# A ring of 20 weight slots instead of 18, and six norms' sums of squares added up on VectorE

### What is the reference?

```python
def rmsnorm(x, g):
    xf = x.astype(jnp.float32)
    y = xf * lax.rsqrt(jnp.mean(xf * xf, axis=-1, keepdims=True) + NORM_EPS)
    return (y * g.astype(jnp.float32)).astype(x.dtype)

        # per layer i, latent stream (context the same unless i is last):
        x_lat = x_lat + m_lat[2] * rmsnorm(y_lat, norm_g[i, 1])
        x_lat = x_lat + m_lat[5] * rmsnorm(ffn(modulate(x_lat, norm_g[i, 2], m_lat[3], m_lat[4])), norm_g[i, 3])
```

### Which lines change?

The ring gets two more slots, in a new tile `spare_reset` of 4096 columns, which also takes in the 512 columns of `chunk_reset`. The room comes from `dynamic_dma_scratch_size=2048` where the program is made. The two new slots are the first two of the ring, and SP fills them (units 0 and 1 of item 0) as soon as it comes to the first chunk of `rw_o` and the last prefix sums have run, ahead of the wait for the end of the scan.

For norms 1, 3, 4, 5, 6 and 7, DVE adds up the squares of tiles 0 to 6 in `rstd` (`fold`), and PE multiplies by ones only that sum and tile 7 (`stat_folded`).

```diff
-UNIT_SLOT, UNIT_RING = 2 * D, 18
+UNIT_SLOT, UNIT_RING = 2 * D, 20
...
-        chunk_reset = sb("chunk_reset", TOK)
+        spare = sb("spare_reset", 2 * UNIT_SLOT)
+        chunk_reset = spare[:, 2 * UNIT_SLOT - TOK:2 * UNIT_SLOT]
...
-            places = [at(off, UNIT_SLOT) for off in (0, 17664, 19712, 25856, 27904)]
+            places = [spare[:, UNIT_SLOT * i:UNIT_SLOT * i + UNIT_SLOT] for i in range(2)]
+            places += [at(off, UNIT_SLOT) for off in (0, 17664, 19712, 25856, 27904)]
...
-        AFTER_GATE, AFTER_W_O, AFTER_TURN, AFTER_RES = 7, 8, 14, 16
+        BEFORE_W_O, AFTER_GATE, AFTER_W_O, AFTER_TURN, AFTER_RES = 2, 9, 10, 16, 18
...
+        def fold_sum(n, width):
+
+            return rstd[:, SEG:SEG + width] if n == 4 else rstd[:, 0:width]
...
             for cid, src in enumerate(chunks):
+                if cid == first["rw_o"]:
+                    sp.wait_ge(S["sums"], 4 * SC)
+                    for u in range(BEFORE_W_O):
+                        sp.dma_start(unit_view("gate", u, u), gu[0, P * u:P * u + P, 0:LT_COLS]).then_inc(unit_in[u], 16)
                 if cid >= RING:
                     sp.wait_ge(*frees[cid - RING])
...
                 for place, (kind, u) in enumerate(LT_NEED if n in LIGHT else NEED):
+                    if UNITS * n + place < BEFORE_W_O:
+                        continue
...
+            def stat_folded(n, width, bank=7):
+
+                pe.wait_ge(S["sq_used"], KT * n - 1)
+                T.matmul(ps[bank][:, 0:width], ones[:, :], fold_sum(n, width), start=True, stop=False)
+                pe.wait_ge(S["sq_ready"], KT * n)
+                T.matmul(ps[bank][:, 0:width], ones[:, :], sq[:, TOK:TOK + width],
+                         start=False, stop=True).then_inc(S["sq_used"], 1)
...
-            project(first["gla_o"], Y1, TOK, 4, lambda n: stat(1, n - 2, TOK) if n >= 2 else None,
-                    lambda k: pe.wait_ge(S["fn_done"], k + 1))
-            stat(1, 6, TOK)
-            stat(1, 7, TOK)
+            project(first["gla_o"], Y1, TOK, 4, None, lambda k: pe.wait_ge(S["fn_done"], k + 1))
+            stat_folded(1, TOK)
...
-                        if half and i in (1, 3):
-                            stat(3 + i // 2, j, SEG, 0)
-                        if half and i == last and j >= 3:
-                            stat(5, j - 3, SEG, 0)
+                        if half and (i, j) in ((1, 4), (3, KT - 1)):
+                            stat_folded(3 + i // 2, SEG, 0)
...
-            for k in range(5, KT):
-                stat(5, k, SEG, 0)
+            stat_folded(5, SEG, 0)
...
-                            if sg == 0 and hid is AL and d == 1:
-                                stat(6, p, SEG)
+                    if sg == 0 and hid is AL:
+                        stat_folded(6, SEG)
...
-                    if 2 * i + j >= 2:
-                        stat(7, 2 * i + j - 2, SEG)
...
-            stat(7, 6, SEG)
-            stat(7, 7, SEG)
+            stat_folded(7, SEG)
...
+            def fold(n, k, width):
+
+                dve.wait_ge(S["sq_ready"], KT * (n - 1) + k + 1)
+                total = fold_sum(n, width)
+                if k > 1:
+                    dve.wait_ge(S["sq_used"], KT * (n - 1) + k)
+                Vv.tensor_tensor(total, total if k > 1 else sq[:, 0:width], sq[:, (k % 2) * TOK:(k % 2) * TOK + width],
+                                 ALU.add).then_inc(S["sq_used"], 1 if k > 1 else 2)
...  # in post_half, after each scaled tile:
+                    if sg == 0 and k >= 2:
+                        fold(4, k - 1, SEG)
...  # ahead of post(1), of post_half(0), of post_half(1), after mix j = 2, and ahead of post(7):
+            for k in range(1, KT - 1):
+                fold(1, k, TOK)      # norm 3, 5, 6, 7 alike, with SEG
...
-    nc = bacc.Bacc("TRN2", target_bir_lowering=False, num_devices=1)
+    nc = bacc.Bacc("TRN2", target_bir_lowering=False, num_devices=1, dynamic_dma_scratch_size=2048)
```

More of the change, by code:

```diff
@@ L277, in hybrid_backbone @@
         GW2A, GW2B = at(4096, D), at(5120, D)
-        HEAD_SUM = chunk_reset[:, 0:HP * 2 * HP].rearrange("p (a b) -> p a b", a=HP)
+        HEAD_SUM = chunk_reset[:, TOK - HP * 2 * HP:TOK].rearrange("p (a b) -> p a b", a=HP)
         HEAD_SPREAD = at(6144, HP, P)
@@ L533, in hybrid_backbone @@
         assert len(unit_slots) == UNIT_RING
-        in_ring = {place: (first["rw_o"] + c) % RING for place, c in ((5, 4), (6, 5), (8, 0), (9, 1), (10, 2), (11, 3))}
+        in_ring = {place: (first["rw_o"] + c) % RING for place, c in ((7, 4), (8, 5), (10, 0), (11, 1), (12, 2), (13, 3))}
         unit_in = [w_in[in_ring[i]] if i in in_ring else sem(f"unit_in{i}") for i in range(UNIT_RING)]
@@ L583, in _ @@
                     row += rows
+            gu, wd = A["moe_w_gu"][0], A["moe_w_d"][0]
             for cid, src in enumerate(chunks):
+                if cid == first["rw_o"]:
+                    sp.wait_ge(S["sums"], 4 * SC)
+                    for u in range(BEFORE_W_O):
+                        sp.dma_start(unit_view("gate", u, u), gu[0, P * u:P * u + P, 0:LT_COLS]).then_inc(unit_in[u], 16)
                 if cid >= RING:
@@ L599, in _ @@
                         sp.dma_start(W2[16 * d:16 * d + 16, d, :], A["gla_w_g2"][0, d]).then_inc(S["small_in"], 16)
-            gu, wd = A["moe_w_gu"][0], A["moe_w_d"][0]
             def fetch_light(e, n, kind, u):
@@ L2144, in _ @@
                     Vv.tensor_copy(csil[2], csil[1]).then_inc(S["csil"], 1)
+            for k in range(1, KT - 1):
+                fold(3, k, SEG)
             post_half(0)
@@ L2198, in segment @@
                         blank()
+                        for k in range(1, KT - 1):
+                            fold(5, k, SEG)
                         post_half(1)
+                    if j == 2 and sg == 0:
+                        for k in range(1, KT - 1):
+                            fold(6, k, SEG)
                     if j == 3:
@@ L2433, in _ @@
                 Vv.tensor_tensor(y, y, in_chunks(gate_bank(p)), ALU.mult).then_inc(S["o_in"], 1)
+            for k in range(1, KT - 1):
+                fold(7, k, SEG)
             post(7, O3, SEG, 1, 0, (1,))
```

### What does the profiler show before the change?

One profiled execution on the slowest core, in us unless ns is written; L12 is line 12 of the kernel. 1 busy time (PEld: TensorE's weight loads), 2 busy tenths in 40 slices (PEclk: granted clock), 3 DMA queues, 4 the chain that ended last, 5 costly groups with the idle time before them and its releaser, 6 DMA issues.

```text
span 2335.7 us, 45435 instructions
## 1 busy us (share of the span) xinstructions
PE 2212.0 (95%) x20331; PEld 1533.3 (66%) x20332; DVE 732.5 (31%) x1292; ACT 478.9 (21%) x859; POOL 55.5 (2%) x165
## 2 busy tenths in 40 slices
PE   7999889999999999888998899999999999999995
PEld 4474664688888877788877887543776443875442
DVE  1032560633330126777376763300000010000001
ACT  3134111311110117453423432200000000000001
POOL 0000000600000000000000000000000000000000
PEclk9999999999999999999999999999999999999998
DMA  8254202532224471102440026799999999999995
GB/s 294 72 201 157 75 1 86 170 106 90 90 90 140 149 252 55 37 4 74 129 172 3 4 74 234 306 419 420 410 406 376 415 419 419 405 409 369 420 420 238
DMA packets 146635, 502.79 MB, mean 215 GB/s; under 512 B 9570, under 2 KB 73380, under 8 KB 129540
## 3 DMA queue, kind: packets, MB, share of 16 engines
q1 hardware_dynamic: 144820, 494.27, 54.8%
q0 software_dynamic: 1616, 5.54, 0.8%
HBM read 498.72 MB, written 1.05 MB: 214 GB/s over the span
## 4 chain that ended last, share of the span: by engine, by line
PE 44%; DVE 4%; DMA 3%; SPq 3%; issue 1%; ACT 1%; DVEq 0%; ACTq 0%
PE banks L1393 10%; PE banks L1166 8%; PE banks L1493 7%; PE banks L1475 4%; PE banks L1420 3%; DMA ring_arena<-in_moe_w_d 3%; PE banks L890 3%; SPq L607 2%; SPq L610 1%; PE banks L1456 1%; PE banks L1406 1%; PE banks L1321 1%; PE banks L1377 1%; DVE ring_arena L2323 1%; PE banks L1113 1%
## 5 line engine op out<-in xcount | busy, mean ns | idle before, releaser
L890 PE MATMUL banks<-ring_arena 128*128 128x256 f32 (+1 forms) x1024 | 312.2, 463 | 5.6 <-ACT ring_arena L1579 4.5
L890 PEld LDWEIGHTS banks<-ring_arena 128*128 128x128 f32 x1024 | 193.3, 191 | 123.4 <-issue 96.0
L1393 PE MATMUL banks<-ring_arena 128*64 128x448 f32 x1288 | 251.5, 542 | 8.5 <-DMA ring_arena<-in_moe_w_gu 8.5
L1030 PE MATMUL banks<-ring_arena 128*128 128x256 f32 x1056 | 235.2, 382 | 3.8 <-ACT ring_arena L1550 2.4
L1166 PE MATMUL banks<-ring_arena 64*64 64x128 f32 (+1 forms) x6080 | 202.3, 258 | 28.6 <-DVE ring_arena L2328 12.8
L1030 PEld LDWEIGHTS banks<-ring_arena 128*128 128x128 f32 x1056 | 200.6, 191 | 34.0 <-ACT ring_arena L1550 3.9
L1166 PEld LDWEIGHTS banks<-ring_arena 64*64 64x64 f32 x6080 | 189.6, 136 | 36.1 <-issue 19.2
L1393 PEld LDWEIGHTS banks<-ring_arena 128*64 128x64 f32 x1288 | 89.6, 137 | 162.8 <-issue 140.4
L1083 PE MATMUL banks<-ring_arena 128*128 128x256 f32 x704 | 157.4, 380 | 0.6 <-issue 0.6
L1083 PEld LDWEIGHTS banks<-ring_arena 128*128 128x128 f32 x704 | 133.0, 190 | 25.4 <-issue 7.6
L1493 PEld LDWEIGHTS banks<-ring_arena 128*64 128x64 f32 x2912 | 139.8, 137 | 6.3 <-issue 6.1
(11 more groups left out here) (373 smaller groups left out, 2393.8 us busy)
## 6 DMA issues: line engine op xcount, KB each, us to landing
ring_arena<-in_moe_w_gu SPq DMA_DIRECT2D x213, 896.0 KB, 18.0
ring_arena<-in_moe_w_d SPq DMA_DIRECT2D x95, 1024.0 KB, 19.3
ring_arena<-in_mod_w SPq DMA_DIRECT2D x48, 1024.0 KB, 6.8
x_stream<-in_moe_w_gu SPq DMA_DIRECT2D x30, 896.0 KB, 18.2
ring_arena<-in_ff_w_gu SPq DMA_DIRECT2D x22, 1024.0 KB, 5.2
ring_arena<-in_ff_w_d SPq DMA_DIRECT2D x22, 1024.0 KB, 4.9
ring_arena<-in_rw_w_rkv SPq DMA_DIRECT2D x20, 1024.0 KB, 5.2
ring_arena<-in_gla_w_in SPq DMA_DIRECT2D x12, 1024.0 KB, 5.6
```

Source lines behind the costliest of these rows:

```text
L890: ins = T.matmul(b[:, 0:width], w[:, k, j * P:j * P + P], src[:, k, :], start=(k == 0), stop=(k == KT - 1))
L1030: ins = T.matmul(ff_bank(bank, q), lhs[:, k, :], rhs[:, k, :], start=(fresh and k == 0), stop=(k == 3), skip_group_check=True)
L1393: ins = T.matmul(ps[bank + b][slots_at(h, CH), 0:LT_BANK], XG[:, k, 0:CH], w[:, col:col + LT_BANK], start=(k == 0), stop=(k == KT - 1), sk ...
```

### How long did it take before?

| what | us |
|---|---|
| median of 3 runs | 2339.78 |
| the runs | 2333.77, 2339.78, 2354.45 |
| the profiled execution | 2337.49 |
| its span, first to last instruction | 2335.7 |
| PE busy in it | 2212.0 (95%) |
| DVE busy | 732.5 (31%) |
| ACT busy | 478.9 (21%) |
| POOL busy | 55.5 (2%) |

### What happened to the run time?

The edit saved 1.6% of the run time.

The median of six runs is **2305.2 us** (2299.4 to 2311.6) against 2339.9 us for six runs of the kernel before: a ratio of 0.984, 95% interval 0.981 to 0.988, 34.6 us shorter. The prediction said 2310 (2301 to 2331). The profiled execution of the changed kernel took 2306.3 us.

The account below looks back on a forecast made before the run. DMA bounds the experts' three long stretches, PE the two short ones; ahead, chains of PE or of ACT and DVE. 17.1 us ahead of the experts plus 12.4 in them gave 29.5: 2310.3 for the median, predicted 2310 (2301 to 2331).

Parts of the forecast that it names:

- Norm 1: Between the projection's tiles, six stats of 0.86 us leave PE, DVE's sums being covered: 5.15 us.
- Norms 3 and 4: Of 16 stats between the tiles four products remain, on a stretch where PE has no gap: 5.2 us.
- Norm 7: Six stats of 0.43 us leave PE between the tiles of `rw_o`, and the experts start earlier: 2.6 us.
- Norms 5 and 6: Around the gates before `rw_k0`, ACT sets the pace without PE in the circle: 4.2 us, between 3.8 and 4.5.
- Two more slots: In the experts, DMA's lead grows by two units: 4.4, 4.0 and 4.0 us in the long stretches, 12.4; bound 13.2.
- The early loads: Units 0 and 1, loaded at `rw_o`, move 4.4 us of transfer into a time without transfers: cost 0.
- rival D: SP, held by an earlier load, sends the early loads late; first 4.4 us lost: 2314.7 us, chance 0.05.
- The scratch: Less descriptor room for POOL's DMAs, 2,048 bytes left: taken as 0 us.
- A: PE sets the experts' pace, so the slots give nothing; 17.1 us remain: 2322.7 us, chance 0.13.
- B: At norm 6, ACT and DVE circle as slowly as ACT and PE; `rates` start late: 2315.2 us, chance 0.14.
- C: POOL's loads behind the scan wait for descriptor room, gates 61.6 us late: 2371.9 us, chance 0.06.

Follow-up runs that it names:

- e4: Changed kernel with a ring of 16 slots instead of 20, the two early loads kept; 2328.7 us.
- e3: Changed kernel with 20 slots, but units 0 and 1 loaded in their turn behind the loads of `rw_o`; 2305.4 us.
- e6: Kernel before with the small scratch (`dynamic_dma_scratch_size=2048`) and nothing else; ratio 0.999 (0.997 to 1.001).
- e1: Kernel before with 20 slots, the two early loads and the small scratch, every norm summed as before; ratio 0.993 (0.990 to 0.995).
- e5: Changed kernel with norm 6 summed by PE tile by tile as before; 2302.2 us in its one run.
- e8: Changed kernel with DVE's mix j = 3 ahead of norm 6's sums and PE's product by ones between `rw_k0`'s first two tiles; 2301.5 us, ratio 0.983.
- e12: Kernel before with 72 more instructions, empty waits, at the head of DVE's program; 2335.8 us.
- e10: Kernel before with 106 more instructions, empty waits, at the head of PE's program; 2337.4 us.
- e13: Kernel before with 80 more instructions at PE's head, placed to be done before PE's first data come; 2333.3 us, ratio 0.999.
- e11: The version of e8 with 150 more instructions, empty waits, at the head of PE's program; 2307.9 us.
- e9: Changed kernel with 150 more instructions, empty waits, at the head of PE's program; 2311.9 us.

### Why was the prediction right, and where it was not?

- **Norm 1**, 5.15: 5.10 from the first tile to the standard deviation. **Norms 3 and 4**, 5.2: 376.28 - 371.07 = 5.21. DVE's sums held up nothing, as the idle rows had said. **Norm 7**, 2.6: 2.6 and 2.5 in two pairs of traces at equal clock.
- **Norms 5 and 6**, 4.2: right at the place where it was read, 1.25 and 2.94 us at `rw_k0`, and `rates` 2.92 earlier. The step that failed is the one from there to the scan: the sum took the start of `rw_k0` for the gain of the stage. ACT sets the pace, as forecast, but PE's new wait of 3 us had been seen as a change of pace only; behind it the clock fell and kept 1.1 us. Measured at the scan, norms 5 and 6 give 3.1 in this profile, and 0.5 (e4) to 3.1 in the five traces with this order.
- **Two more slots**, 12.4: 13.7, above the forecast's own bound of 13.2. The mechanism was right; the term was sized by PE's idle time, of which 9.3 us went, and part of the wait stood as busy time, of which 4.5 went. (In the third long stretch PE was busy for 97.4%, not for over 98%; that changes nothing.) The rule "a unit's transfer for each slot and long stretch" holds from 16 to 20 slots; that a tenth would be lost where a wait is spread over many units was too careful.
- **The early loads**, cost 0: right, but they are worth 0 as well, and rival D's 4.4 us were wrong (e3).
- **The scratch**, 0: right, by 8 us of cover that the prediction had not shown. It argued from the size of the loads; POOL does wait, for up to 8.6 us (e6).
- **Rivals**: A fell with e1, B with e5, C with e6, D with the issue at 1193.61 us.
- **Missing from the sum**: the end of the program, 6.6 us in the profile, in the runs between nothing and some 5. Shortening PE's program by 150 instructions was a part of the change that had no term. Between scan and experts the clock took 6.5 us in the profile, the 3.9 lost and norm 7's 2.6; the prediction had set +-3 us aside for the clock in the whole, which was too narrow.
- **The total**: 29.5 us were forecast, 34.6 measured, 31.1 +- 2.1 at equal clock. The forecast's terms, as measured in the traces, add up to 29.7 (5.1, 5.2, 3.1, 2.6 and 13.7), so the mechanisms carry the forecast; that the sum comes so close is in part luck, since the slots gave 1.3 us more and norms 5 and 6 gave 1.1 less. The rest is the end of the program and spells of the clock.

### What carries over to other kernels?

Where DMA and PE take turns as the bound, a ring slot is worth one unit's transfer for each change of turns, until PE waits no more; PE's idle time shows only part of what is to be had. Count the turns in the windows, and don't pay for loading early into a time when DMA is idle anyway. When work moves from a busy engine to an idle one, look for the place where the first now waits for the second: 3 us of that were followed by a lower clock in all five traces that had it, and moving the sums by one step in both orders (e8) turned 1.8 us at the scan into 4.9. Compare runs at equal clock, and with the kernel before in the same batch, when the effect is below one per cent, and check the end of the program when its length has changed.

### What did the runs show of the hardware?

- GpSimd with 2,048 bytes of scratch waited 8.60 us ahead of a load (e6); with the scratch of before the same load followed its predecessor at once.
- The lower clock can fall on `rw_k0` without the new wait too. Where norm 6 was summed as before, it did not come in four traces (the kernel before, e1, e5, e12), and in three (e6, e10, e13) it stayed for some 17 us and the scan came 7.9 us later. In e8 and e11 it did not come.
- Up to three more instruction packets, 3 to 5 us apart, came at the end of the program, by where PE's last loop lay, with e9 as the exception; the profile shows 6 to 7 us for that.
- Products that wait for weights can count as busy: with 16, 18 and 20 slots the same products keep PE busy for 817.8, 813.6 and 809.2 us.
